# Reordering the start of a hybrid attention/gMLP block: GpSimd's layer norm products, decay-row transposes, and 32 more filling matmuls

### What is the reference?

```python
h = rmsnorm(x, norm1_g)
q, k, v, f_logit, u, sv, gates = split(h @ w_in)
logf = log_sigmoid(f_logit + b_f)                 # (B,S,8)
c = cumsum(logf, axis=1)
# attention, 8 heads x 64: causal softmax of
#   q_t.k_s / 8 + c_t - c_s
y_a = attention(q, k, v, c) @ w_a
# spatial gating: windows of 128 positions, 8 groups x 64
vn = layernorm(gelu(sv), ln_v_g, ln_v_b)
y_b = (gelu(u) * (mask(w_s) @ vn + b_s)) @ w_b
x = x + (sigmoid(g_a) * y_a + sigmoid(g_b) * y_b) @ w_o
x = x + square(relu(rmsnorm(x, norm2_g) @ w_up)) @ w_down
return rmsnorm(x, normf_g)
```

### What does the change do?

GpSimd's wait for the third x (the first half of position 2), the loads of wf and of the first two pair weights behind it, and the clearing of a part of wsTb move from ahead of all layer norm products to behind the second of them; the clearing gets a wait for both products. In the list of stage 1, 20 filling matmuls are put between n0 and the first s units, and the filling behind c2 goes from 36 to 48. The transposes a7, a8, a9, a10 and a11 move up against the projections k7, k4 and q0, c12 moves down behind a9, and a10 and a11 now come before k4. Nothing else is changed, and the arithmetic is the same.

```diff
@@ -57,11 +57,11 @@
 CHUNKS = [4, 5, 0, 1, 6, 2, 7, 3]
 OWN_POS = [0, 1, 4, 6]
 STAGE1 = """
-w16 x0.0 x0.1 n0 s0 s1 s2 s3 r0 c0 x1.0 x1.1 c1 c2 w36 n1 u0 x2.0 u1 x2.1 u2 u3 s4 c3 bias n2 s5 m0 x3.0 s6 x3.1 f1 s7
-u4 n3 m1 x4.0 u5 u6 x4.1 f0 v0 u7 r1 v2 f2 n4 x5.0 m2 x5.1 v3 v1 c4 f3 n5 x6.0 x6.1 c5 m3 q1 k3 v4 n6 s8 m4 u8 u9 m5
-x7.0 x7.1 c6 s9 s10 f4 f6 n7 c7 u10 k6 v5 f5 q4 u11 f7 z s11 u12 cum r2 u13 off v7 c8 c9 s12 s13 m6 u14 a0 c10 a1 c11
-s14 s15 r3 a2 m7 v6 a3 k0 a4 a5 m8 c12 k1 a6 k7 a7 m9 k4 a8 a9 c13 q0 c14 a10 a11 c15 m10 m11 u15 k2 m12 m13 k5 score
-q6 m14 m15
+w16 x0.0 x0.1 n0 w20 s0 s1 s2 s3 r0 c0 x1.0 x1.1 c1 c2 w48 n1 u0 x2.0 u1 x2.1 u2 u3 s4 c3 bias n2 s5 m0 x3.0 s6 x3.1
+f1 s7 u4 n3 m1 x4.0 u5 u6 x4.1 f0 v0 u7 r1 v2 f2 n4 x5.0 m2 x5.1 v3 v1 c4 f3 n5 x6.0 x6.1 c5 m3 q1 k3 v4 n6 s8 m4 u8
+u9 m5 x7.0 x7.1 c6 s9 s10 f4 f6 n7 c7 u10 k6 v5 f5 q4 u11 f7 z s11 u12 cum r2 u13 off v7 c8 c9 s12 s13 m6 u14 a0 c10
+a1 c11 s14 s15 r3 a2 m7 v6 a3 k0 a4 a5 m8 k1 a6 a7 k7 a8 a9 c12 m9 a10 a11 k4 c13 q0 c14 c15 m10 m11 u15 k2 m12 m13 k5
+score q6 m14 m15
 """
 KINDS = {"w": "warm", "x": "sq", "n": "n", "k": "k", "v": "v", "q": "q", "f": "f", "u": "u", "s": "s", "r": "rsv", "c": "ctr", "m": "mix", "a": "aug"}
 
@@ -1110,14 +1110,6 @@
             for i in range(2):
                 load(WU[:, i * 2048:(i + 1) * 2048], wproj_d[0, :, i * 2048:(i + 1) * 2048], d_WU[i])
             load(wsTb[:], wsT_d[:, :], d_wsTb)
-            w.wait_ge(d_x[4], 16)
-            load(wf[:], wf_d[:, :], d_wf)
-            load(Wp[0][0][:], wpair_d[0, 0], d_Wp[0][0])
-            load(Wp[0][1][:], wpair_d[0, 1], d_Wp[0][1])
-            w.wait_ge(d_wsTb, 16)
-            e.memset(wsTb[64:128, :].rearrange("p (g i) -> p g i", i=128)[:, :, 0:64], 0.0).then_inc(g_ws, 1)
-            w.wait_ge(g_ws, 1)
-
             def clear_rows(c):
 
                 e.memset(KBt[c][0:64, :], 0.0).then_inc(g_zero, 1)
@@ -1137,6 +1129,14 @@
                     w.wait_ge(d_lng, 16)
                     e.tensor_tensor(vln_of(blk)[:], vtmp[blk % 2][:], lng[:], ALU.mult).then_inc(g_vln, 1)
                     if blk == 1:
+                        w.wait_ge(d_x[4], 16)
+                        load(wf[:], wf_d[:, :], d_wf)
+                        load(Wp[0][0][:], wpair_d[0, 0], d_Wp[0][0])
+                        load(Wp[0][1][:], wpair_d[0, 1], d_Wp[0][1])
+                        w.wait_ge(d_wsTb, 16)
+                        w.wait_ge(g_vln, 2)
+                        e.memset(wsTb[64:128, :].rearrange("p (g i) -> p g i", i=128)[:, :, 0:64], 0.0).then_inc(g_ws, 1)
+                        w.wait_ge(g_ws, 1)
                         load(Wp[0][2][:], wpair_d[0, 2], d_Wp[0][2])
                         load(identb[:], cst_d[:, 0:128], d_identb)
                 elif item[0] == "z":
```

### Where does the old version spend its time?

The page is one execution under the profiler, slowest core; times in us unless marked ns, Lnnn a source line. Parts: engine busy times, 40 slices in busy tenths (PEclk is TensorE's granted clock), DMA queues, the critical chain, the costliest instruction groups (busy, mean ns, idle before and its releaser), DMA issues.

```text
span 1163.2 us, 22599 instructions; the slowest of 8 cores (1158.2 to 1163.2 us)
## 1 busy us (share of the span) xinstructions
PE 1115.3 (96%) x8122; PEld 581.0 (50%) x8256; DVE 468.2 (40%) x741; ACT 561.3 (48%) x743; POOL 278.5 (24%) x371
## 2 busy tenths in 40 slices
PE   6799989999999999999999999999999999999996
PEld 2265546666666665544444444444444444444442
DVE  2378653333333322152222466333444443331335
ACT  3688678888888889942222332111111111113332
POOL 1114323021011021052222003333333333333220
PEclk8899999999999999999999999999999999999998
DMA  7956021010010040075000834111111222130113
GB/s 191 219 194 150 2 43 31 2 34 3 1 35 2 2 71 13 2 125 121 1 1 1 191 109 73 37 37 37 37 37 37 37 37 41 33 57 17 73 73 145
DMA packets 19947, 68.35 MB, mean 59 GB/s; under 512 B 3056, under 2 KB 3216, under 8 KB 15632
## 3 DMA queue, kind: packets, MB, share of 16 engines
q0 software_dynamic: 6736, 31.51, 15.5%
q1 hardware_dynamic: 12816, 35.36, 9.6%
q10 hardware_dynamic: 288, 0.03, 0.0%
HBM read 89.27 MB, written 8.98 MB: 84 GB/s over the span
## 4 chain that ended last, share of the span: by engine, by line
PE 86%; DMA 5%; DVE 3%; issue 2%; ACT 2%; POOL 1%; SPq 0%; DVEq 0%; ACTq 0%; POOLq 0%
PE pss L670 19%; PE pss L689 19%; PE pss L461 10%; PE pss L361 6%; PE pss L523 5%; PE pss L654 5%; PE pss L358 4%; PE pss L620 4%; PE pss L615 4%; PE pss L579 2%; PE pss L574 2%; PE pss L547 2%; DMA xbuf<-xprev 2%; DMA xbuf<-xown 1%; PE pss L377 1%
## 5 line engine op out<-in xcount | busy, mean ns | idle before, releaser
L1090 DVE TENSOR_TENSOR x1T<-pss,x1T 128x512 f32<-128x512 f32 x224 | 154.2, 691 | 263.0 <-PE pss L689 244.0
L768 ACT ACTIVATE PT<-pss 128x1024 bf16<-128x1024 f32 x224 | 225.0, 1023 | 37.6 <-PE pss L461 25.6
L689 PE MATMUL pss<-aT,fdn 128*128 128x512 bf16 x1003 | 224.5, 379 | 1.9 <-DVE x1T L1090 0.8
L670 PE MATMUL pss<-h2T,fup 128*128 128x512 bf16 x1003 | 224.5, 379 | 1.1
L862 ACT ACTIVATE rl<-pss 128x512 f32<-128x512 f32 x128 | 76.4, 597 | 306.7 <-PE pss L670 305.2
L1214 POOL TENSOR_TENSOR aT<-rl 128x512 bf16<-128x512 f32 x128 | 133.9, 1046 | 261.1 <-ACT rl L862 261.1
L689 PEld LDWEIGHTS pss<-aT,fdn 128*128 128x128 bf16 x1024 | 100.0, 98 | 121.9 <-issue 1.2
L670 PEld LDWEIGHTS pss<-h2T,fup 128*128 128x128 bf16 x1024 | 100.2, 98 | 120.8
L523 PEld LDWEIGHTS pss<-V,PT 128*128 128x128 bf16 x2176 | 107.2, 97 | 62.8 <-issue 4.2
L523 PE MATMUL pss<-V,PT 128*128 128x65 bf16 x2176 | 118.3, 193 | 2.5 <-POOL PT L1162 1.6
L1162 POOL TENSOR_SCALAR_AFFINE_SELECT PT<-PT 128x128 bf16<-128x128 bf16 x128 | 37.3, 296 | 275.7 <-ACT PT L768 244.5
(11 more groups left out here) (152 smaller groups left out, 1170.8 us busy)
## 6 DMA issues: line engine op xcount, KB each, us to landing
xbuf<-xprev SPq DMA_DIRECT2D x8, 1024.0 KB, 7.4
xres<-xown SPq DMA_DIRECT2D x32, 256.0 KB, 5.2
fup<-w_up POOLq DMA_DIRECT2D x8, 1024.0 KB, 8.6
fdn<-w_down POOLq DMA_DIRECT2D x8, 1024.0 KB, 8.8
out<-ostg SPq DMA_DIRECT2D x32, 256.0 KB, 2.0
xbuf<-xown SPq DMA_DIRECT2D x6, 1024.0 KB, 6.6
Wb<-wmrg POOLq DMA_DIRECT2D x8, 768.0 KB, 13.6
Wp<-wpair POOLq DMA_DIRECT2D x12, 256.0 KB, 5.3
```

What stands on the lines that cost most here:

```text
L670: ins = e.matmul(ps(fc), fup[e8 % 2][:, kc * 512 + fc * 128:kc * 512 + (fc + 1) * 128], h2T[:, kc * T + I * 512:kc * T + (I + 1) * 512], s ...
L689: ins = e.matmul(ps(4 + dc % 4), fdn[e8 % 2][:, fc * 1024 + dc * 128:fc * 1024 + (dc + 1) * 128], aT[n % 4][:, fc * 512:(fc + 1) * 512], s ...
L768: e.activation(out=PT[k % 4][:, :], in_=ps(sb, 2), func=AF.Exp, scale=0.125).then_inc(a_e, 1)
L1090: e.tensor_tensor(xsl(dc, I), ps(4 + dc % 4), xsl(dc, I), ALU.add).then_inc(v_dn, 1)
```

### How long did it take before?

| | before |
|---|---|
| median of 3 runs | 1165.34 us |
| the profiled execution's own time | 1164.83 us |
| its span (slowest core) | 1163.2 us |
| PE busy | 1115.3 us (96%) |
| ACT busy | 561.3 us (48%) |
| DVE busy | 468.2 us (40%) |
| POOL busy | 278.5 us (24%) |
| PE share of the chain that ended last | 86% |

### What did the forecast say?

The prediction took TensorE to be the bound from 60 us on. Products 4.5 us, filling 1 us and transposes 2 us summed to 7.5 us, giving 1158 us, range 1154 to 1163.

### What happened to the run time?

Run time went down by 0.84%.

| | before | after |
|---|---|---|
| median of 5 runs | 1166.15 us | 1158.09 us |
| span of the profiled execution | 1163.2 us | 1153.1 us |
| PE busy | 1115.3 us (96%) | 1116.6 us (97%) |
| DMA share of the chain that ended last | 5% | 2% |

The ratio of after to before is 0.9916 (95% interval 0.9902 to 0.9931). Of 1166.15 us that is 9.8 us less (8.0 to 11.4). The two medians are 8.06 us apart; one of the five runs before and two of the five after were disturbed, which the ratio leaves out, and the other three after took 1154.91, 1155.29 and 1158.09 us. The kernel became faster by somewhat under 1%.

A forecast was written before the change was run, and what follows sets the result against it.

The forecast's parts named there:

- TensorE is the bound from 60 us on: Whole kernel: TensorE hardly idles after 180 us, so work brought forward in the first 60 us should reach the end.
- 4.5 us for the products: Norm of position 1: GpSimd's products ahead of the third x wait start it about 7 us sooner; 4.5 us counted.
- 1 us for the filling: Behind n0 and ahead of n1: 20 and 12 more fillers spare TensorE's early work the low clock; 1 us together.
- 2 us for the transposes: First score: wait and low clock go, 3.5 us; waits for PSUM copies return about 1.5 us; 2 us net.
- The way in which it would have ended slower: The 20 fillers stay at low clock, take 8.5 us, delay first s units 3.7 us; with copy waits, near 1168 us.

### Why was the prediction right, and where it was off?

The prediction had forecast 1158 us, 7.5 us less than before, as the sum of three parts: 4.5 us for GpSimd's products, 1 for the filling matmuls and 2 for the transposes. The median came to 1158.09 us, and the ratio says 9.8 us less (8.0 to 11.4). That the median met the forecast so closely is luck: by the ratio the gain was 2.3 us more than forecast. The direction and the main cause were right; the start was undersized, and the part of the filling was reasoned as if it stood by itself.

**The main cause** is the norm of position 1. ScalarE had to centre block 2 before it, and for that needed a buffer that GpSimd's first product frees; GpSimd in turn sat waiting for the third x (the transfer of the first half of position 2), for the sake of three loads that are needed later. The transfer landed at 43.6 us on core 4; the prediction's 44.1 is the start of GpSimd's first load behind it. With GpSimd's products moved ahead of that wait and nothing else changed, the kernel became 5.0 us faster (3.3 to 6.8). With GpSimd's order left alone and only the centring of block 2 put behind the norm in ScalarE's order, it became 5.6 us faster (3.6 to 7.5). Two different ways to take the norm out from behind that wait give the same, so it is this wait and neither the product nor the loads. The Trainium skill, "TensorE: Matmul & The Clock Gate", section "Architectural detail: the array is 16× 32×32, not 1× 128×128", calls the queues of ScalarE and VectorE strict first-in first-out. For ScalarE the traces before and after agree, as the norm, whose sums had ended at 41.52 us, ran at 48.63 behind the centring and at 41.68 once that had its buffer.

**TensorE is the bound from 60 us on, so what is won early reaches the end**: right in what follows from it. From the first transpose in attention to the end both kernels take 980 us, and the 9.9 us that the profiled cores gained up to there are the measured gain. Its reading was loose: TensorE idles 0.1 to 0.2 us in each 20 us from 60 to 100 us, and 1 to 3 only from 100 to 180; and the chain that ended last passes, before and after, through VectorE's products and a transfer of x between 80 and 122 us (10.99 us from 96.88, after 10.49 us from 89.17). These came earlier with the rest.

**4.5 us for the products**, of the 7 us by which the norm was to begin sooner, since TensorE must first be done with the u units and x of position 2 must have landed: right in its mechanism. The norm began 6.95 us sooner on core 4, but the s unit could start only when the u units were done, at 48.28 us, 3.9 sooner, and finish 6.1 us sooner since it no longer crawled. What the term left out stands behind it, as core 4 shows, before:

```profile
40.08 1.44 PE L348 MATMUL pss<-sq,onesb 128*128 128x512 bf16 x3 [0.78 <-ACT sq L728]
...
50.13 5.39 DVE L890 SCALAR_TENSOR_TENSOR hown<-xbuf,gains,rstd 128x512 bf16<-128x512 f32 x8 [14.81 <-ACT rstd L737]
...
57.58 2.54 PE L348 MATMUL pss<-sq,onesb 128*128 128x512 bf16 x6 [0.22 <-issue]
```

and after:

```profile
50.45 1.90 PE L348 MATMUL pss<-sq,onesb 128*128 128x512 bf16 x8
```

Before, TensorE got the inputs of that s unit piece by piece from VectorE (8 in 5.39 us), and was at 1.2 GHz in the norm of position 2: six of its sums took 2.54 us, where eight take 1.90 us now. So the lead on core 4 grew from 6.1 us at the bias matmuls to 7.6 at the norm of position 3, and this start of 7.6 us was forecast as 5.5, products and filling together. That is the mis-sized step.

**1 us for the filling**: the step that was argued wrongly, though its size was fair. The 20 filling matmuls ahead of the first s units were to end near 20 us and let those units end sooner; they ended at 21.0 us, and the units ended at 28.1 us in place of 27.7. From the first sum of position 0 to that of position 1 the kernels with these 20 take 27.9 to 28.9 us on the mean of the cores, those without them 28.5 to 29.5: some 0.6 us, no more than two executions of the same code differ by there (0.7). The 12 ahead of the norm of position 1 were to spare its sums the low clock: they did, with 1.02 us for the last four sums, where before three of them took 1.44 us. But a term of its own this is not. The 32 filling matmuls alone gave nothing (ratio 1.0001, 0.9991 to 1.0010), because TensorE then waits longer in front of the same norm. Beside the moved products, the stretch from the first sum of position 1 to the bias matmuls takes 13.0 us without any of the new fillers, 12.1 with the 20, 11.5 with the 12, and 11.4 with both. The filling is worth some 1.6 us in this stretch; the 12 give nearly all of it and the 20 over half, and leaving one set out could not be told from the whole change in the time (1158.59 us without the 20 and 1156.05 without the 12, against 1158.09). The sum of the three parts run alone, 5.0 + 0 + 2.1 = 7.1 us, falls short of 9.8 by 2.7. In the stretches of the timelines it nearly closes: the products alone take 6.3 us out of the two stretches in which they act, the transposes alone 2.0, and with the 1.6 us of filling that makes 9.9. That the products gave 5.0 us in the time and 6.3 in the timelines may be the slower second part in that kernel's profiled execution (see the end); this was not shown.

**2 us for the transposes**, 3.5 us of wait and low clock gone and 1.5 us of waits for copies back: right. The new order alone gave 2.1 us (1.1 to 3.3). On core 4 the wait of 2.18 us at the first score and the low clock behind it (8 matmuls in 3.12 us) went, and waits of 0.49 and 0.36 us for PSUM copies came; the allowance of 1.5 us for them was a little high.

**The way in which it would have ended slower**, a clock that stays low in the 20 fillers, did not come about: they took 6.61 us, not 8.5. The near 1168 us given for that case do not follow from its terms: 3.7 us lost in place of 1 won, and 3 us of waits for copies in place of 1.5, leave 1.3 of the 7.5 us, which is near 1164. By the Trainium skill, "TensorE: Matmul & The Clock Gate", section "What's actually happening", activity releases the clock from its throttled default. The trace agrees: the fillers began at 1.2 GHz, 0.43 us apart, and the s units behind them ran at 2.4 GHz, 32 matmuls in 7.07 us.

### What carries over to other kernels?

Where one list orders all engines, look for an item that stands ahead of a critical one on an in-order engine and needs a buffer from a third engine: follow the wait to its root, which here was a GpSimd wait for a transfer that only later loads wanted. Moving either the wait or the blocked item cured it here (5.0 and 5.6 us). Filling matmuls paid here only once TensorE itself was the bound in the stretch behind them (1.6 us); with a wait of another engine in front they moved idle time about (nothing, within 1.2 us). Judge such parts by marks in the timelines of all cores, as parts of 1 us drown in the spread of the times.

### What was unexpected of the hardware?

The first transfers do not arrive alike on all cores: in the kernel before, the first s units started between 16.4 and 19.1 us, on six of the eight cores when the transfer of WSV had landed. A stretch that leans on a transfer differs by core as well: from the first sum of position 1 to the bias matmuls the eight cores took 14.5 to 18.5 us before and 16.4 to 22.2 us with the filling alone, and 11.4 us on every core after the change.

In the profiled execution with GpSimd's products moved alone the cores of one die took 983.4 us from the first transpose in attention to the end, those of the other 980.7, with the same work. The stretch views of one core of each, 1 and 5, show it only as a hundredth of the granted clock (us, PE busy, PEclk, DMA share, GB/s):

```profile
180.00:600.00 420.00, 415.36 (x4367) 1.00 0.15 29
...
180.00:600.00 420.00, 416.40 (x4328) 0.99 0.16 29
```

With the transposes reordered alone it was 983.0 against 981.4 us, and in the whole change without the 20 filling matmuls the other die took longer, 982.1 against 979.9. What sets it was not looked into. Its 2.7 us are more than each of the smaller parts of this change is worth.
